# A hybrid encoder layer on one core: TensorE's expert code as a hardware loop of fourteen passes instead of fourteen written-out copies

## The chip, the cores and the metric

The kernel runs on one core of a Trainium2 chip, in one launch. The metric is the device time of the run in microseconds (us), lower is better. Each engine (TensorE, called PE in the profile; VectorE, DVE; ScalarE, ACT; GpSimd, POOL; SyncE, SP) has a sequencer of its own, which reads that engine's instruction stream and holds it at semaphore waits.

## The reference

One encoder layer is applied to 1024 prompt tokens and 256 sample tokens with shared weights, all in float32: a normed projection, differential attention beside a Hyena branch, a gated merge, cross-attention into 256 memory tokens, and then the part that matters here, a mixture of 16 experts in which each expert picks its tokens:

```python
def expert_choice_ffn(h, w_router, w_gate, w_up, w_down):
    ...
    aff = jax.nn.softmax((xt @ w_router).astype(F32), axis=-1)
    g, idx = lax.top_k(aff.T, cap)
    xe = xt[idx]
    he = jax.nn.silu(jnp.einsum('ecd,edf->ecf', xe, w_gate)) * jnp.einsum('ecd,edf->ecf', xe, w_up)
    ye = jnp.einsum('ecf,efd->ecd', he, w_down) * g[..., None].astype(h.dtype)
    y = jnp.zeros((T, D), h.dtype).at[idx.reshape(-1)].add(ye.reshape(-1, D))
```

Each expert takes 128 prompt rows and 32 sample rows, has a gate, an up and a down matrix of 1024 x 1024, and adds its rows, scaled, into the residual. A final RMS norm follows.

## The kernel before

The kernel is written engine by engine: each engine has one block with its instructions in an order laid out by hand, and the engines meet only at named semaphores. A wait is `eng.wait_ge(sem, value)`; the values count up over the whole program, so those of the expert stage are linear in the expert's number `e`: `kept(e, h, n)` is `14 * e + 7 * h + n`, `w_summed(e, c, n)` is `24 * e + 8 * c + n`, `silu_done`, `summed` and `xet_done` are made alike.

In the expert stage, the last third of the program, the five engines do this:

- SP loads the weights of the next expert in three pairs of 2 MB transfers (`expert_pairs`, L655), a pair as soon as its buffers are free. It does so in a loop of its own, `with sp.Fori(1, NE) as e` (L673).
- POOL gathers the expert's token rows and scatters the results, in `pool.Fori(1, NE - 1)` (L861).
- DVE and ACT form sums of weight blocks and of token blocks, copy partial products out of PSUM, apply SiLU, and scale. Both do so in `Fori(1, NE - 1)` loops (L3105 and L2195) for experts 1 to 14; experts 0 and 15 are written out.
- PE does the products. The matrices are cut in 2 x 2 blocks and multiplied in seven products in the manner of Strassen. The piece of work is `unit` (L1631 is its matmul): 16 matmuls in the program, each of which stands in the trace as two, so 32 matmuls and 32 weight loads, on four 32-column groups of the array. `gate_up(e, h, ...)` is nine units for each half `h`, `down(e)` nine more, and between them stand 20 transposes (`turn_half` L1614, `turn_slots` L1604 and L1609, `turn_quarters` L1619). `expert(e, first)` strings these together.

PE's block calls `expert` in a Python loop, `for e in range(1, NE - 1)`, so that fourteen copies of the expert's code stand in PE's stream, with every semaphore value a constant. Counted in the code, one copy of `expert(e, False)` has 53 calls of `wait` (L892 is the line of the helper). What PE does in one copy differs from what it does in the next in these 53 values alone: no tile or address depends on `e`.

At the seam between two experts the order on PE is this. The last unit but one of `down(e)` waits for `wt_sum` and for `y_out` at `e * DYS + 3`; the last unit waits for `y_out` at `e * DYS + 4`. `y_out` is counted by DVE's `y_added` (L3060). The first unit of `gate_up(e + 1, 0)` then waits for `w_in_0`, `xet_ready` and `y_act` at `(e + 1) * DYA - 1`, which ACT counts (L2161); its second unit waits for the next count of `y_act`, its third among others for `y_out` at `(e + 1) * DYS`. The first unit of `down` waits for four semaphores: `w_in_2`, `he_ready`, `gate_silu` and `gu_kept`.

Of the kernel before, what the change touches and what calls it, by code (L numbers as in the profile page):

```python
# [32 lines left out]
NE, FF = 16, 1024  # L33
# [117 lines left out]
def encoder_kernel(nc, a, out_p, out_s):  # L151
# [10 lines left out]
    with ExitStack() as ctx:  # L162
# [721 lines left out]
        def _(pe):  # L884
# [863 lines left out]
            def expert(e, first):  # L1748
                gate_up(e, 0, first, MID)
                gate_up(e, 1, first, LATE)  # L1750
                wait("gu_sum", summed(e, 1, LATE, "hb"))
                turn_half(1)
                turn_slots(e + 1, False)
                down(e)

            turn_slots(0, True)
            expert(0, True)
            for e in range(1, NE - 1):
                expert(e, False)
            last_e = NE - 1  # L1760
            gate_up(last_e, 0, False, MID)
# [1436 lines left out]
```

## Time and profile before

| what | value |
|---|---|
| time, median of 3 runs | 2653.6 us (2653.22 to 2653.66) |
| the profiled execution, its own time | 2653.22 us |
| its span, first to last instruction | 2651.4 us |
| granted TensorE clock, mean | 0.984 |
| PE busy | 2538.1 us, 96% of the span |
| DVE busy | 1505.1 us, 57% |
| ACT busy | 681.0 us, 26% |
| POOL busy | 459.5 us, 17% |

The span leaves out 1.8 us of the execution's own time, the part before the first and after the last instruction. Times of rows are counted from the span's start. The busy time counts only instructions that work on data; what a sequencer does by itself (register arithmetic, branches, waits that stand as an instruction of their own, issue of a DMA) is marked with a q behind the engine's name (PEldq, DVEq, ACTq, SPq) and is not in it. PE is the matmul stream and PEld the weight loads that run beside it.

### The profile page before, as it was taken

The page shows a single profiled execution, that of the slowest core. Times are in us where ns is not written, and L with a number is a line of the kernel's source. Part 1 is how long each engine was busy: PE and PEld are TensorE (multiplying, and loading weights), DVE is VectorE, ACT ScalarE, POOL GpSimd, SP SyncE. Part 2 cuts the span into 40 slices and gives each one's busy share as a digit, 9 for nine tenths or more (in the row PEclk, how much of TensorE's full clock was granted, in tenths as well). Part 3 has the DMA queues.
Part 4 walks back from the last instruction along what each step waited for, and adds up shares of the span by engine and source line. Part 5 has one row for each costly group of instructions (what it writes and reads, how often), then busy time and mean ns, then how long its engine had stood idle before and what let it go on. Part 6 is the DMA issues. An engine that isn't in the chain of part 4 may idle for free.

```text
span 2651.4 us, 49015 instructions
## 1 busy us (share of the span) xinstructions
PE 2538.1 (96%) x20567; PEld 1566.4 (59%) x20567; DVE 1505.1 (57%) x2280; ACT 681.0 (26%) x1674; POOL 459.5 (17%) x397
## 2 busy tenths in 40 slices
PE   7999899999989999999999999994999999999997
PEld 4554455765567777774467468443655655655653
DVE  5556825166775112133440025357888888888885
ACT  3120000144452110101211013111333333333333
POOL 0120103200000100123020001120233233233231
PEclk9999999999999999999999999996999999999998
DMA  5010202000000101012111300135878778878876
GB/s 161 27 57 0 93 9 79 1 1 17 1 24 25 48 24 48 24 64 111 32 32 32 127 32 1 64 143 190 279 267 298 279 267 297 280 267 297 280 267 245
DMA packets 190047, 317.53 MB, mean 120 GB/s; under 512 B 6122, under 2 KB 69951, under 8 KB 189216
## 3 DMA queue, kind: packets, MB, share of 16 engines
q1 hardware_dynamic: 181952, 292.87, 31.5%
q0 software_dynamic: 7904, 21.76, 3.2%
q8 instruction: 162, 2.65, 0.4%
q14 instruction: 29, 0.24, 0.0%
HBM read 288.40 MB, written 26.21 MB: 119 GB/s over the span
## 4 chain that ended last, share of the span: by engine, by line
PE 88%; DVE 8%; ACT 1%; issue 1%; DMA 1%; SPq 0%; POOL 0%; POOLq 0%; DVEq 0%; ACTq 0%
PE banks L1631 27%; PE banks L888 25%; PE banks L1219 9%; PE banks L1079 5%; PE banks L1391 5%; PE banks L1308 5%; PE banks L1484 4%; PE banks L1099 2%; PE banks L1155 2%; DVE arena L2419 2%; PE banks L904 1%; PE banks L1114 1%; PE banks L1614 1%; DMA arena<-in_w_exp_up 1%; DVE arena L2964 1%
## 5 line engine op out<-in xcount | busy, mean ns | idle before, releaser
L888 PE MATMUL banks<-arena 128*128 128x128 f32 (+2 forms) x2934 | 769.9, 422 | 20.5 <-ACT arena L1820 8.0
L1631 PE MATMUL banks<-arena 128*32 128x256 f32 x13536 | 742.6, 380 | 3.2 <-DVE arena L2943 1.9
L888 PEld LDWEIGHTS banks<-arena 128*128 128x128 f32 x2934 | 491.9, 191 | 313.8 <-issue 262.4
L1631 PEld LDWEIGHTS banks<-arena 128*32 128x32 f32 x13536 | 437.1, 110 | 294.2 <-issue 11.4
L2964 DVE TENSOR_TENSOR arena<-arena 128x1024 f32<-128x1024 f32 x370 | 455.5, 1255 | 21.1 <-PE banks L1631 10.8
L721 POOL TENSOR_TENSOR arena<-arena 128x512 f32<-128x512 f32 (+2 forms) x124 | 184.2, 1499 | 1278.5 <-DMA arena<-in_w_br_hyena 569.0
L1219 PE MATMUL banks<-arena 128*128 128x320 f32 x896 | 243.2, 432 | 0.5 <-ACT arena L1932 0.5
L1219 PEld LDWEIGHTS banks<-arena 128*128 128x128 f32 x896 | 169.8, 190 | 70.4 <-ACT arena L1932 1.0
L2089 ACT ACTIVATE arena<-banks 64x256 f32<-64x256 f32 x224 | 84.4, 377 | 279.7 <-PE banks L1631 279.7
L1079 PE MATMUL banks<-arena 128*128 128x512 f32 (+1 forms) x384 | 142.9, 522 | 2.5 <-DVE arena L2459 2.5
L2990 DVE TENSOR_TENSOR arena<-banks,arena 64x256 f32<-64x256 f32 x224 | 95.3, 426 | 55.3 <-ACT arena L2089 46.3
L1308 PE MATMUL banks<-arena 128*128 128x512 f32 x280 | 122.6, 593 | 0.7 <-ACT arena L1976 0.7
L1391 PE MATMUL banks<-arena 128*128 128x320 f32 x448 | 121.0, 433 | 0.5 <-ACT arena L2009 0.5
L2519 DVE TENSOR_REDUCE att<-banks 128x1 f32<-128x1024 f32 (+1 forms) x80 | 81.4, 1059 | 64.1 <-PE banks L1099 64.1
L1882 ACT ACTIVATE arena<-banks,att 128x1024 f32<-128x1024 f32 (+1 forms) x80 | 78.8, 986 | 124.7 <-DVE att L2519 124.7
L1391 PEld LDWEIGHTS banks<-arena 128*128 128x128 f32 x448 | 85.0, 190 | 36.7 <-ACT arena L2009 1.0
L1079 PEld LDWEIGHTS banks<-arena 128*128 128x128 f32 x384 | 70.8, 191 | 55.4 <-issue 52.5
L1484 PE MATMUL banks<-arena 128*128 128x512 f32 x224 | 98.3, 593 | 0.0
L811 POOL TENSOR_TENSOR arena<-arena 128x256 f32<-128x256 f32 x15 | 15.4, 1029 | 427.3 <-ACT arena L2124 427.3
L1308 PEld LDWEIGHTS banks<-arena 128*128 128x128 f32 x280 | 52.2, 190 | 61.8 <-issue 60.3
L1099 PE MATMUL banks<-arena 64*128 64x512 f32 (+1 forms) x288 | 72.6, 619 | 12.4 <-ACT arena L1882 11.7
L2643 DVE TENSOR_TENSOR arena<-arena,banks 128x512 f32<-128x512 f32 x40 | 27.5, 687 | 88.9 <-PE banks L888 88.9
(285 smaller groups left out, 2259.3 us busy)
## 6 DMA issues: line engine op xcount, KB each, us to landing
arena<-in_w_exp_gate SPq DMA_DIRECT2D x32, 2048.0 KB, 9.1
arena<-in_w_exp_up SPq DMA_DIRECT2D x32, 2048.0 KB, 14.3
arena<-in_w_exp_down SPq DMA_DIRECT2D x32, 2048.0 KB, 17.9
arena<-in_w_in SPq DMA_DIRECT2D x36, 512.0 KB, 4.1
arena<-in_x_prompt SPq DMA_DIRECT2D x8, 1024.0 KB, 8.4
residual_rows<-arena SPq DMA_DIRECT2D x10, 512.0 KB, 2.6
normed_rows<-arena SPq DMA_DIRECT2D x10, 512.0 KB, 2.6
arena<-residual_rows SPq DMA_DIRECT2D x5, 1024.0 KB, 12.2
```

What stands on the lines that cost most here:

```text
L721: done.inc(pool.tensor_tensor(out, l, r, op))
L888: last = pe.matmul(out, l, r, start=(n == 0), stop=(n == len(pairs) - 1))
L1079: last = pe.matmul(PS[:, job_bank(h, j), n * cn:(n + 1) * cn], WQK[h][part][:, k, :], UT[:, k, c0:c0 + cn], start=(k == 0), stop=(k == KD ...
L1099: last = pe.matmul(PS[:, 2 * c + n // 512, 0:m], q[half, tiles[i]], k[half, k0 + n:k0 + n + m], start=True, stop=True, tile_position=(c * ...
L1219: last = pe.matmul(PS[:, 3 * (g % 2) + bank, 0:GN], l[:, k, :], r[:, k, :], start=(k == 0 and which in (G1, G2, G5)), stop=(k == 3), skip_ ...
L1308: last = pe.matmul(PS[:, bank, :], l[:, k, :], r[:, k, :], start=(k == 0 and which in (G1, G2, G5)), stop=(k == 3), skip_group_check=which ...
L1391: last = pe.matmul(PS[:, 3 * (g % 2) + bank, 0:GN], l[:, k, :], r(k), start=(k == 0 and which in (G1, G2, G5)), stop=(k == 3), skip_group_ ...
L1484: last = pe.matmul(PS[:, bank, :], l[:, k, :], r[k] if which == G7 else r[:, k, :], start=(k == 0 and which in (G1, G2, G5)), stop=(k == 3 ...
L1631: last = pe.matmul(PS[CS * o:CS * (o + 1), bank, 0:256], lhs[:, k, :], r[:, k, rhs], start=(start and k == 0), stop=(k == 3), tile_positio ...
L2089: act.activation(KEPT7[n][rows, :], PS[side, 6 + (n % 2 if n < 6 else 0), 0:256], ACT.Copy).then_inc(sem["gu_kept"], 1)
L2964: dve.tensor_tensor(out[:, ks, :], l[:, ks, :], r[:, ks, :], ALU.subtract).then_inc(sem["wt_sum"], 1)
L2990: dve.tensor_tensor(dst, src, KEPT7[n][rows, :], ALU.add).then_inc(sem["gu_sum"], 1)
```

## The change

PE's loop over the experts 1 to 14 becomes a hardware loop on PE alone. The code of `expert` is emitted once, the loop's register `e` counts from 1 to 14, and each of the 53 waits takes its value from a register that is worked out from `e`. The order of matmuls, transposes and waits on PE stays, and no other engine's code changes.

```diff
             turn_slots(0, True)
             expert(0, True)
-            for e in range(1, NE - 1):
+            with pe.Fori(1, NE - 1) as e:
                 expert(e, False)
             last_e = NE - 1
             gate_up(last_e, 0, False, MID)
```

## Rows read from the trace of the kernel before

**Rows 1.** The page: span, busy time by engine, and two instruction queues.
```profile
span 2651.4 us, 49015 instructions
PE 2538.1 (96%) x20567; PEld 1566.4 (59%) x20567; DVE 1505.1 (57%) x2280; ACT 681.0 (26%) x1674; POOL 459.5 (17%) x397
...
q8 instruction: 162, 2.65, 0.4%
q14 instruction: 29, 0.24, 0.0%
```
**Rows 2.** The page: the chain that ended last, by engine.
```profile
PE 88%; DVE 8%; ACT 1%; issue 1%; DMA 1%; SPq 0%; POOL 0%; POOLq 0%; DVEq 0%; ACTq 0%
```
**Rows 3.** Busy time in windows: one expert each, then fifteen experts.
```profile
core 0: us, PE busy (x) PEld busy (x) DVE busy (x) ACT busy (x) POOL busy (x), PEclk, DMA share, GB/s
...
1884.70:1934.50 49.80, 49.79 (x892) 29.91 (x888) 43.37 (x60) 19.32 (x54) 15.02 (x15) 1.00 0.82 282
...
1834.90:2581.60 746.70, 744.84 (x13228) 448.02 (x13224) 647.64 (x883) 289.99 (x809) 217.89 (x217) 1.00 0.82 283
```
**Rows 4.** Groups of instructions in one expert's window, 1884.7 to 1934.5.
```profile
L1631 PE MATMUL banks<-arena 128*32 128x256 f32 x872 | 47.9, 379 | 0.0
...
L1631 PEld LDWEIGHTS banks<-arena 128*32 128x32 f32 x868 | 27.9, 110 | 18.6 <-issue 0.3 <-DVE arena L2964 0.2
```
**Rows 5.** PE's separate wait instructions (L892): whole program, one expert, the seam.
```profile
L892 PEldq EVENT_SEMAPHORE  x516: 51/51/5592, 12.3 to 2617.4; - x172
...
L892 PEldq EVENT_SEMAPHORE  x18: 51/51/51, 1887.0 to 1933.4; - x18
...
L892 PEldq EVENT_SEMAPHORE  x2: 51/51/51, 1929.7 to 1933.4; - x2
```
**Rows 6.** Timeline around the seam between experts 1 and 2.
```profile
1929.20 0.49 DVE L3060 SCALAR_TENSOR_TENSOR arena<-banks,gnow,arena 64x256 f32<-64x256 f32 x1
...
1931.00 0.49 DVE L3060 SCALAR_TENSOR_TENSOR arena<-banks,gnow,arena 64x256 f32<-64x256 f32 x1
...
1932.92 0.47 ACT L2161 ACTIVATE arena<-banks,gnow 64x256 f32<-64x256 f32 x1 [1.25 <-PE banks L1631]
...
1934.65 0.47 ACT L2161 ACTIVATE arena<-banks,gnow 64x256 f32<-64x256 f32 x1 [1.26 <-PE banks L1631]
```
**Rows 7.** Timeline before the first unit of down, expert 1.
```profile
1917.31 0.60 ACT L2105 ACTIVATE arena<-banks 128x512 f32<-128x512 f32 x1 [0.25 <-PE banks L1614]
...
1917.98 0.41 PE L1609 MATMUL banks<-ident_sb,arena 128*128 128x128 f32 x2
1918.33 5.39 PE L1631 MATMUL banks<-arena 128*32 128x256 f32 x96
```
**Rows 8.** ACT's loop (L2195) in a window around the first seam: duration ns, first and last start.
```profile
L2195 ACTq FUSED_REGOPS  x2: 50/50/50, 1884.9 to 1935.0; - x2
...
L2195 ACTq COMPARE_BRANCH  x1: 45/45/45, 1934.7 to 1934.7; - x1
```
**Rows 9.** The same for DVE's loop (L3105).
```profile
L3105 DVEq FUSED_REGOPS  x2: 63/63/63, 1885.0 to 1935.2; - x2
...
L3105 DVEq ALU_OP  x1: 40/40/40, 1934.8 to 1934.8; - x1
L3105 DVEq COMPARE_BRANCH  x1: 63/63/63, 1934.8 to 1934.8; - x1
```
**Rows 10.** Register arithmetic ahead of waits in those loops, all passes.
```profile
L2156 ACTq ALU_OP  x84: 35/35/38, 1920.3 to 2576.7; - x84
...
L2989 DVEq ALU_OP  x182: 40/40/40, 1888.3 to 2563.3; - x182
```
**Rows 11.** DMA issues: sizes and median us from issue to landing.
```profile
residual_rows<-arena SPq DMA_DIRECT2D x10, 512.0 KB, 2.6
...
arena<-in_lambda_q POOLq DMA_DIRECT2D x2, 32.0 KB, 3.5
```
**Rows 12.** SP's weight transfers around the seam.
```profile
1916.80 0.37 SPq L655 DMA_DIRECT2D arena<-in_w_exp_gate  x1
1917.27 0.53 SPq L655 DMA_DIRECT2D arena<-in_w_exp_up  x1
1934.64 1.71 SPq L655 DMA_DIRECT2D arena<-in_w_exp_down  x2
...
arena<-in_w_exp_up SPq DMA_DIRECT2D x32, 2048.0 KB, 14.3
```

## Prediction

> **What bounds the kernel now.** I read the page first. PE is busy for 96% of the span [rows 1], and the chain that ended last runs over PE for 88% of it [rows 2]. The stage that the diff touches is tighter still. A window of one expert lasts 49.80 us and PE is busy in 49.79 of them, and over fifteen experts in 744.84 of 746.70 us, at the full granted clock [rows 3]. So in this stage no wait of PE's is left to shorten, and whatever makes PE late by a microsecond makes the end late by a microsecond. DVE has 6.4 us of room per expert and ACT 30 [rows 3]. One unit is 32 matmuls, and 872 recorded matmuls fill 47.9 us [rows 4], 0.055 us each, so a unit is about 1.75 us of work.
>
> The second thing to read is how PE's sequencer stands to its array. Of the 53 waits of an expert, 18 stand as instructions of their own, 51 ns each [rows 5], 0.9 us in all, and yet the array is not idle: the sequencer runs ahead and hides them. How far ahead decides this case.
>
> The third is where the instructions come from. Queue q8 moved 2.65 MB in 162 packets, 16.4 KB each [rows 1]. PE ran 20,567 matmuls, 20,567 loads and 516 waits [rows 1, 5], 41,650 instructions; that is 63.6 bytes per instruction and one packet per 257. I read q8 as PE's code, streamed in as it runs. The packets took 0.4% of 16 engines' span: 0.004 x 16 x 2651.4 / 162 = 1.05 us each. Queue q14 moved 0.24 MB [rows 1], by the same 63.6 bytes some 3,800 instructions, while the other engines ran 4,351 counted ones besides their register work [rows 1]. They ran more than was fetched, so their loops turn without fetching their code again. Their bodies are small, though: DVE does 60 and ACT 54 counted instructions per expert, against PE's 892 + 888 [rows 3]. PE's body is 892 + 888 + 18 instructions, 114 KB, seven packets.
>
> **The change, part by part.**
>
> (a) *Thirteen taken branches.* The pass count is 14, so PE jumps back 13 times. Where the code is at hand the jump is cheap: ACT's branch starts at 1934.7 and the loop's first register operation at 1935.0 [rows 8], DVE's at 1934.8 and 1935.2 [rows 9], so 0.3 to 0.4 us, and neither engine stops work for it.
>
> (b) *The code at the jump's target.* Seven packets back, the loop's first instructions may be gone, and then PE's sequencer must wait for a fetch. No row shows such a wait. From below it costs nothing (the body is still there, as in the other engines' loops), and the packet alone is 1.05 us. From above the dearest small transfer on the page bounds it, 3.5 us from issue to landing for 32 KB [rows 11]. A fetch is an issue and a landing, and the nearest is the shortest such row, 2.6 us [rows 11]; I take 2.6.
>
> (c) *What covers it.* The sequencer can't come to the branch before the last unit's wait is met, that is when DVE's L3060 of 1931.00 ends, 1931.49 [rows 6]. The last unit then still has to run: ACT's L2161, which waits for its end, starts at 1934.65 [rows 6], and less the 0.38 us of a matmul [rows 4] the last one began at 1934.25. So there are 1934.25 - 1931.49 = 2.76 us of array work behind which the jump can hide, if PE's queue takes a whole unit. It did take much: the wait instruction at 1929.7 [rows 5] ran as L3060 ended at 1929.69 [rows 6], a unit before that unit's work was due. From the 2.76 go the jump (0.3), and the first unit's three wait values with the loop's own register operation, four operations of 35 to 63 ns [rows 8 to 10] with a like time between them, 0.3. About 0.15 goes for reading the 64 instructions of the last unit and for handing over the first of the next, an estimate with no row behind it. 2.0 us are left. With 2.6 for the fetch PE's array stands still for 0.6 us at each jump: 13 x 0.6 = 7.8 us. The ends are 0 (fetch of 1.05) and 1.5 us (3.5), that is 0 to 19.5 us. If the cover were gone, because PE finishes its queue before it jumps, each jump would cost 2.6 + 0.3 + 0.3 = 3.2 us, 13 x 3.2 = 42.
>
> The transfers don't get in the way at that moment. The last pair before the seam is issued at 1917.27 and lands some 14.3 us later, 1931.6, and the next goes out at 1934.64 [rows 12].
>
> The Trainium skill (Runtime: NRT & Kernel Launch, Instruction fetch mechanics) says that instructions are prefetched in sequence in 16 KiB blocks, and that a taken branch to a block outside the two-block window waits for a fetch. The packet size of q8 agrees; the wait itself no row before can show. The same section gives PE 128 KiB of instruction memory, 2048 instructions; were all of that kept for a jump back, the body would fit and (b) would cost nothing, which is the first rival.
>
> (d) *53 register-valued waits in place of constants.* The other loops show what this adds: about one register operation per wait (84 in 14 passes at one line of ACT, 182 at one of DVE), 35 to 40 ns [rows 10]. 53 of them at 0.04 to 0.1 us with the gap between two are 2 to 5 us of sequencer time per expert, next to 50 us of array work that it leads; they hide as the 0.9 us of [rows 5] does. They show only where the sequencer has just been released by a late count and several values follow before the next matmul. The place is the first unit of down. ACT's L2105 ends at 1917.91, the transposes after it start at 1917.98 and the unit at 1918.33 [rows 7], and four waits stand there, of which two follow the one that was late. One to two tenths of a microsecond might show. I take 0.1 x 14 = 1.4 us, ends 0 and 2.8. If a register-valued wait kept the sequencer from reading on, it would show at each unit; the DVE and ACT rows, busy through their branches, speak against it.
>
> (e) *What it gives back.* PE loads 115 KB of code less per expert if the body stays, which is 7 packets; the transfers have 18% of free time in the stage and PE waits for none of them [rows 3, 4], so nothing. The idle that could go is the "issue" part of the weight loads, 0.3 us per expert [rows 4], at most 14 x 0.3 = 4.2 us.
>
> **Sum.** 7.8 + 1.4 = 9.2 us on 2653.22, the profiled execution's own time [the table], which is within 0.4 us of the median of the runs: 2662.4, told as 2663.
>
> **Rivals.** What a measurement of this kernel can tell from no change is about 0.2%, 5.3 us.
>
> *Hidden or resident.* Either the fetch is nearer 1.05 us plus a short request and fits into the 2.0 us, or the body is still there as in the other engines' loops. For it: the 2.76 us of work behind the last wait. It decides at a fetch of 2.0 + 5.3/13 = 2.4 us; below that the kernel is not measurably slower. The time would be 2653 to 2658.
>
> *Two fetches in a row.* After the jump only one packet's worth is there, and the loop's head need not stand at its start; if the rest of it is used up before the next packet lands, PE stops again. It would take a fetch at the long end, 3.5 us: 1.5 for the first and up to 0.5 for the second, 13 x 2.0 = 26, at most 2682. Against it: half a packet is 128 instructions, 64 matmuls, 3.5 us of array work.
>
> *No cover.* The jump waits until the queue is drained, or the queue holds less than a unit: +35 to +55, 2688 to 2708. Against it: ACT and DVE branch while their last instruction still runs [rows 6, 8, 9].
>
> *Faster.* Only by (e), at most 4.2 us and less than can be told.
>
> **How the numbers follow.** My forecast, a partly hidden fetch, 2658.5 to 2671: 0.42. Hidden or resident, 2652.5 to 2658.5: 0.33, of which 0.10 is for a resident body. Long or double fetches, 2671 to 2686: 0.13. No cover, above 2686: 0.09. Measurably faster: 0.03. The range leaves out the last two: 2652.5 to 2686. Slower by more than 0.2% is above 2658.9: 0.62; within 0.2%: 0.35; faster: 0.03.
>
> **What would show it.** Right, step by step: ahead of the first unit of each pass from the second on, PE's matmuls show an idle time of about 0.6 us that falls to "issue" or to PE's sequencer, and nowhere else within the pass; the period goes from 49.8 to about 50.5 us; q8 still moves about 2.65 MB, as each pass fetches the body again (if the body stays, q8 falls towards 1 MB and the idle time is nil, and then (b) is wrong). Register operations appear on PE at the waits' line, about 53 per pass of 35 to 60 ns. What would make the prediction wrong is a fetch well away from 2.6 us, a queue shorter than a unit, or register-valued waits that stall PE at every unit, which would lengthen every unit above 1.75 us and not the seam alone.

## The result: 5% slower, and the profile after

The changed kernel takes 2786.7 us (median of 4 runs, 2782.67 to 2790.04), the kernel before 2653.41 us in the same comparison. The ratio is 1.0502, 95% interval 1.0484 to 1.0521: 133.3 us slower. The forecast was 2663 us, the range 2652.5 to 2686. The sign was right and the size off by a factor of fourteen (9.6 us forecast). For 13 jumps back, 133.3 us are 10.25 us each.

First the page of the changed kernel, the lines that answer [rows 1] and [rows 2]:

```profile
span 2782.8 us, 49450 instructions
...
PE 2574.6 (93%) x20567; PEld 1565.4 (56%) x20567; DVE 1501.6 (54%) x2280; ACT 680.1 (24%) x1674; POOL 429.5 (15%) x397
...
PEclk9999999999999999999999999889999998999999
...
q8 instruction: 189, 3.10, 0.5%
...
PE 85%; DVE 8%; issue 4%; ACT 1%; DMA 1%; SPq 0%; POOL 0%; POOLq 0%; DVEq 0%; ACTq 0%
```

The span grew by 131.4 us. PE's busy time grew by 36.5 us for the same 20,567 matmuls, against 2538.1 in [rows 1], so part of the loss is slower matmuls and not idle time. The chain has 4% of "issue" where there was 1%, and the code queue q8 moved 189 packets instead of 162: a loop that exists once in memory was fetched more often than fourteen written-out copies.

Next, who waited on PE, from the first seam to the last (us in total, times, longest):

```profile
PE banks L1631 <- issue: 94.5, 26, 5.5
```

Twenty-six idle times, two for each jump, together 94.5 us. With the 36.5 us of slower matmuls that is 131.0 of the 131.4 us. The timeline of PE and its loads shows both of a jump (start, duration; idle time in brackets):

```profile
1927.65 2.99 PE L1631 MATMUL banks<-arena 128*32 128x256 f32 x52
...
1933.00 1.06 PE L1631 MATMUL banks<-arena 128*32 128x256 f32 x12 [2.36 <-issue]
...
1939.26 6.05 PE L1631 MATMUL banks<-arena 128*32 128x256 f32 x76 [5.20 <-issue]
```

The array stops, does 12 matmuls with their loads, and stops again for longer. The loop's own instructions (L1758) and the waits' (L892) on PE's sequencer, with min/median/max in ns:

```profile
L1758 PEldq COMPARE_BRANCH  x14: 83/3358/3842, 1929.3 to 2711.7; - x14
...
L892 PEldq ALU_OP  x462: 32/32/42, 1883.1 to 2708.1; - x154
...
L892 PEldq FUSED_REGOPS  x140: 37/37/51, 1879.6 to 2696.4; - x140
```

The thirteen taken branches last 3.3 to 3.8 us, mean 3.47; the one not taken lasts 83 ns. On ACT a taken branch is 45 ns [rows 8]. The last view is busy time in windows: a whole pass, and in it the part behind the second idle time.

```profile
1929.30:1989.20 59.90, 52.33 (x892) 29.75 (x884) 43.24 (x61) 19.28 (x55) 12.71 (x15) 0.94 0.69 234
...
1936.00:1942.80 6.80, 3.54 (x36) 1.71 (x40) 0.31 (x1) 0.38 (x1) 3.63 (x6) 0.50 1.04 289
1942.80:1989.20 46.40, 46.40 (x824) 27.12 (x820) 39.58 (x56) 18.29 (x52) 6.77 (x7) 1.00 0.64 230
```

A pass takes 59.9 us against 49.80 in [rows 3]. From 1936.0 to 1942.8 the granted clock is 0.50, that is 1.2 instead of 2.4 GHz: TensorE had been idle twice just before, and the first matmuls after the idle time run at half speed. The DMA column is the other thing to see: in that stretch the 16 engines are full (1.04), in the rest of the pass they are at 0.64.

### The profile page after: what moved, and what is told of

It reads as the page before. It is cut to its first block, busy times and chain, and to the rows that moved or that the text cites. A ratio compares the mean times of both kernels' runs of the same rounds, so it can differ in the third digit from the quotient of the medians.

```text
span 2782.8 us, 49450 instructions
## 1 busy us (share of the span) xinstructions
PE 2574.6 (93%) x20567; PEld 1565.4 (56%) x20567; DVE 1501.6 (54%) x2280; ACT 680.1 (24%) x1674; POOL 429.5 (15%) x397
## 4 chain that ended last, share of the span: by engine, by line
PE 85%; DVE 8%; issue 4%; ACT 1%; DMA 1%; SPq 0%; POOL 0%; POOLq 0%; DVEq 0%; ACTq 0%
PE banks L1631 27%; PE banks L888 24%; PE banks L1219 9%; PE banks L1079 5%; PE banks L1391 4%; PE banks L1308 4%; PE banks L1484 3%; PE banks L1099 2%; PE banks L1155 2%; DVE arena L2419 2%; PE banks L904 1%; PE banks L1114 1%; PE banks L1614 1%; DMA arena<-in_w_exp_up 1%; DVE arena L2964 1%
## 5 line engine op out<-in xcount | busy, mean ns | idle before, releaser
L1631 PE MATMUL banks<-arena 128*32 128x256 f32 x13536 | 782.9, 391 | 98.2 <-issue 94.5
```

What stands on the lines that cost most here:

```text
L1631: last = pe.matmul(PS[CS * o:CS * (o + 1), bank, 0:256], lhs[:, k, :], r[:, k, rhs], start=(start and k == 0), stop=(k == 3), tile_positio ...
```

## The experiments

Eleven kernels ran. "First" and "second" are the two idle times of a jump. A block is the code that one packet of q8 brings, 256 instructions in 16.4 KB, and the head is the loop's first instruction.

**1. The register-valued waits without the jump.** The experts are written out again, and the register is raised in straight code.

```diff
-            with pe.Fori(1, NE - 1) as e:
-                expert(e, False)
+            r = pe.alloc_register("expert_no")
+            pe.reg_mov(r, 1)
+            for _ in range(1, NE - 1):
+                expert(pe.snap(r, min_val=1, max_val=NE - 2), False)
+                pe.reg_add(r, r, 1)
```

> Edit: the fourteen experts are written out again, but each wait still takes its value from a register that is raised by one per expert; there is no jump. Theory (the jumps cost it all): two idle times per pass vanish, the time goes back to the kernel before, 2653 to 2657 us. Rival (53 register-valued waits slow PE's sequencer): a good part of the 133 us stays, 2700 us or more, spread over all units of an expert.

Measured: 2652.66 us, ratio 0.9996 (0.9987 to 1.0006). The same 462 and 140 register operations stand on PE at L892, and an expert takes what it took before:

```profile
L892 PEldq ALU_OP  x462: 32/32/42, 1883.1 to 2573.0; - x154
```
```profile
1934.50:1984.30 49.80, 49.79 (x892) 29.89 (x885) 43.35 (x60) 19.34 (x55) 15.10 (x16) 1.00 0.81 281
```

Register-valued waits cost nothing measurable here; the jump costs it all.

**2. The loop's head at the start of a block of code.**

```diff
-            with pe.Fori(1, NE - 1) as e:
+            with nc.Fori(1, NE - 1, engines=[mybir.EngineType.PE], head_slot={mybir.EngineType.PE: 0}) as e:
```

> Edit: the hardware loop stays, only its first instruction is placed at the start of a 256-instruction block of code. Theory (the second idle time, 4.8 us, is the fetch of the next block, which is not yet asked for when the few instructions left in the first block are used up): it vanishes, the first, 2.5 us per jump, stays, and less work runs at half clock: 2685 to 2715 us. Rival (after a jump the next block is never asked for ahead, or the second idle time comes from loaded transfers alone): the idle time moves but stays, 2760 us or more.

Measured: 2714.07 us, ratio 1.0228 (1.0211 to 1.0245). The theory held, 2685 to 2715 us was expected. The second idle time is gone:

```profile
PE banks L1631 <- issue: 38.6, 13, 3.3
```

Thirteen idle times, 2.97 us each, under taken branches of 3.98 us. PE is busy for 24.0 us longer than before, 1.85 us per jump: the clock is at half for a shorter while. 60 of the 133 us are left.

**3. The prefetch hint for the closing branch**, the head where the change put it.

```diff
+            with nc.Fori(1, NE - 1, engines=[mybir.EngineType.PE], hint_back_edge=True) as e:
```

> Edit: the loop's place stays as in the changed kernel, and a prefetch hint for the closing branch stands as the first instruction of each pass. Theory: the branch instruction falls from 3.4 us to about 0.1 us and the first idle time vanishes, the second stays: 2715 to 2755 us. Rival (the hinted block is thrown out again before the branch, a whole body later): nothing changes, 2787 us.

Measured: 2656.9 us, ratio 1.0011 (1.0001 to 1.0021). My theory missed: it left the second idle time standing, and both are gone at all thirteen jumps. The loop's lines, the code queue, and a pass:

```profile
L1758 PEldq BRANCH_PREFETCH_HINT  x14: 31/31/45, 1882.9 to 2530.3; - x14
...
L1758 PEldq COMPARE_BRANCH  x14: 80/216/253, 1932.7 to 2579.9; - x14
...
q8 instruction: 72, 1.18, 0.2%
```
```profile
1932.70:1982.50 49.80, 49.79 (x892) 29.91 (x888) 43.33 (x61) 19.30 (x55) 15.08 (x15) 1.00 0.80 279
```

The branch takes 0.2 us and q8 moves 72 packets. By the packet records of the trace no pass after the first fetched any code. The body, some 1817 instructions or 8 blocks, stays in PE's instruction memory. So it fits, and something in the unhinted loop pushes it out. The changed kernel moved 189 - 72 = 117 packets more, 9 for each of the 13 jumps: its 8 blocks and one besides.

The hint has one price. One idle time is left on PE, 2.7 us, and it lies behind the last pass, where the loop is left:

```profile
PE banks L1631 <- issue: 2.7, 1, 2.7
```

There the packet with the next code starts only 1.6 us after the branch that is not taken has ended. It fits the 2.8 us by which this kernel is slower than the one before, which the interval leaves between 0.3 and 5.6.

**4. Both.** The diff is those of 2 and 3 together.

> Edit: both, the head at the start of a block and the prefetch hint. Theory: both idle times vanish and with them the half clock, 2653 to 2665 us. Rival (jumping itself costs several us beyond the fetches): at least 13 x 2 us stay, 2680 us or more.

Measured: 2653.59 us, ratio 1.0003 (0.9993 to 1.0013). No price of the jump itself is left. Nor does PE stop at the loop's end: with the head at a block's start some 230 instructions of the last block stand behind the loop, against 2 or 3 in experiment 3.

**5 and 6. Two experts per pass**, without and with the hint: 6 jumps, a body of 3632 instructions that touches 16 blocks.

```diff
+            with pe.Fori(1, NE - 1, 2) as e:
+                expert(e, False)
+                expert(e + 1, False)
```

> Edit: the loop takes two experts per pass, so PE jumps back 6 times instead of 13, over a body twice as long. Theory (a fixed price of 10.2 us per jump: the jump's own fetch, the next block's, and the half clock after them): 2653 + 6 x 10.2 = 2714 us, 2705 to 2725. Rival (the price grows with the body, or lies in the passes and not in the jumps): 2740 us or more.

> Edit: two experts per pass, and the prefetch hint. With one expert per pass the hint took the price away and PE's instruction queue moved 72 packets in place of 189, so there the body stayed in PE's instruction memory. Theory A (what the hint does is to keep the loop from being pushed out by code beyond its end): a body of 14 blocks can't stay, the hint does not help, 2700 to 2725 us. Theory B (the hint fetches the target ahead of the jump, whatever was kept): about 2655 to 2665 us, with about 160 packets or more.

Measured: 2715.82 us (1.0241, 1.0223 to 1.0258) and 2708.72 us (1.0208, 1.0189 to 1.0228). The first is 61.6 us over its own before, 10.3 us for each of 6 jumps: the price is the jump's. That it is the same 10.3 us is in part luck, as its parts moved in the profiled execution: 3.32 us for the first idle time, 4.38 for the second and 2.0 for the slower matmuls, where the changed kernel has 2.46, 4.81 and 2.8. In the second the branch is shorter, but the array still stops twice, 1.45 and 4.10 us in the mean. The branches of the two:

```profile
L1758 PEldq COMPARE_BRANCH  x7: 83/4332/4556, 1977.8 to 2638.7; - x7
```
```profile
L1758 PEldq COMPARE_BRANCH  x7: 88/2137/2477, 1985.6 to 2636.8; - x7
```

So the hint of experiment 3 worked above all by what it kept (theory A). It also starts the target's fetch earlier, which theory A did not have. By the packet records of experiment 5 two packets follow one another around each branch, that of the block behind the loop and then, 1.1 us after the branch's start, the target's. In experiment 6 there is one, the target's, 0.2 us before the branch's start, and the branch ends some 2 us sooner (2.28 against 4.33 us in the mean). A packet's record does not name its block, so this is read from the order; the counts agree, 17 packets per pass in the mean without the hint and 16 with it. The hint puts the target in the place of the block behind.

**7. The head in the middle of a block**, `head_slot={PE: 128}`.

> Edit: the loop's head stands in the middle of a block, with 128 instructions left in it, where the changed kernel has about 28 and the placed one 256. Theory (the next block comes a fixed 6.5 us after the branch ends, wherever the head stands): the second idle time is 6.5 - 0.35 - 128 x 0.027 = 2.7 us, between 5 (28 left) and 0 (256 left), and the time lies between 2714 and 2787, near 2750 us. Rival (the next block is asked for at the branch and only 28 instructions are too few): no second idle time, about 2714 us.

Measured: 2729.93 us, ratio 1.0284 (1.0263 to 1.0305). The second idle time is 1.2 us in the mean of 13, from 0.16 to 2.40, not the 2.7 us expected; the time lies between those of the other two heads, 20 us below the forecast. The direction is shown (28 instructions left: 4.81 us; 128: 1.2; 256: none). What the arithmetic left out is the clock. These are the 62 matmuls between the two idle times, at the first jump and at the third:

```profile
1940.90:1946.20 5.30, 5.30 (x62) 2.76 (x63) 1.65 (x2) 0.38 (x1) 4.68 (x5) 0.68 1.04 375
...
2052.10:2055.70 3.60, 3.60 (x62) 2.01 (x63) 1.19 (x2) 0.38 (x1) 2.81 (x4) 1.00 1.04 399
```

At seven jumps they take 5.3 us, as part of them runs at half clock, and the second idle time is 0.42 us in the mean; at the other six they take 3.6 us, and it is 2.0. It ends 5.8 to 6.4 us after the branch does, in the changed kernel 5.8 to 6.9, so a next block that comes some 6 us after the branch, wherever the head stands, fits both.

**8. Where the limit is: seven loops of transposes** at PE's start, three passes each, while no weights move.

```diff
+            for turns, slot, hint in ((832, 0, False), (960, 0, False), (1088, 0, False),
+                                      (832, 0, True), (960, 0, True), (1088, 0, True), (832, 200, False)):
+                with nc.Fori(0, 3, engines=[mybir.EngineType.PE], hint_back_edge=hint,
+                             head_slot={mybir.EngineType.PE: slot}) as _:
+                    for _t in range(turns):
+                        pe.transpose(PS[:, 4, 0:P], ident[:, :], ident[:, :])
```

> Edit: the kernel before, with seven loops of transposes of the identity matrix put at PE's start, three passes each, while no weights are transferred; their results are not used. Bodies of 1664, 1920 and 2176 instructions at a block's start (7, 8 and 9 blocks of 256), each without and with the hint, and 1664 with the head 56 instructions before a block's end. Theory (8 blocks are held, and without the hint one block beyond the loop's end is fetched and pushes the oldest out): the branch takes 0.2 to 0.4 us for 7 blocks, 3 us or more for 8 and 9 without the hint; with the hint 0.2 to 0.3 us for 7 and 8. Rival (only two blocks are held, and the hint fetches ahead): 3 us or more for all three without the hint.

One run, 4834.22 us, read for its branches and packets alone. The branches of each loop in that order, each in a window of its own (the first window also catches the entry of the second loop, 313 ns; one value of each loop, 76 to 88 ns, is the branch not taken):

```profile
L897 PEldq COMPARE_BRANCH  x4: 76/220/313, 99.8 to 281.6; - x4
...
L897 PEldq COMPARE_BRANCH  x3: 79/3293/3545, 386.2 to 599.2; - x3
...
L897 PEldq COMPARE_BRANCH  x3: 79/3505/3686, 718.0 to 959.2; - x3
...
L897 PEldq COMPARE_BRANCH  x3: 80/226/254, 1050.1 to 1231.7; - x3
...
L897 PEldq COMPARE_BRANCH  x3: 80/216/228, 1338.4 to 1548.0; - x3
...
L897 PEldq COMPARE_BRANCH  x3: 88/363/372, 1670.8 to 1908.4; - x3
...
L897 PEldq COMPARE_BRANCH  x3: 79/3605/3849, 1999.2 to 2184.9; - x3
```

Without the hint 7 blocks turn at 0.2 us, 8 and 9 blocks cost 3.3 to 3.7. With the hint 8 blocks turn at 0.2 too. With the hint 9 blocks, of which the theory said nothing, turn at 0.36 to 0.37. The last loop is the first one's body, 1664 instructions, with its head at slot 200, so that it touches 8 blocks instead of 7: 3.6 to 3.8 us. Size and blocks touched part here, and the blocks touched decide. By the packet records of the trace, the loops of 7 blocks and the hinted one of 8 fetched nothing in their second and third pass, and the unhinted one of 8 fetched 9 packets in each: its 8 blocks and one beyond the end. The theory held: eight blocks are kept, and the block behind the loop, fetched ahead on entering the last one, pushes out the first, which the jump then needs, and so on round. The hinted loop of 9 blocks also fetched 9 packets in each pass, its own and none beyond; the last of them, by its place in the order the target's, starts 6.5 to 7 us before the branch, so the target has landed when the jump comes. Not kept, but fetched in time, costs next to nothing either. In experiment 6 the loop ends after some 20 instructions of its last block, and that start was too late.

**9 and 10. The down weights later.** SP issues those 4 MB only when PE is four units into the next expert: 9 in the changed kernel, 10 in the kernel before.

```diff
                     if not first and n == 2:
-                        sp.wait_ge(sem["dn_mm"], e * DN)
+                        sp.wait_ge(sem["gu_mm"], GU * e + 4)
```

> Edit: the changed kernel, but SP issues the 4 MB of down weights only when PE has done the fourth unit of the next expert, after the place of the second idle time. Theory (the second idle time is so long because the fetch of the next block runs into those transfers; in the probe, with no transfers about, its packet started 0.6 us after the branch ended, in the changed kernel 4.1 us after): the second idle time falls from 4.8 to about 2.0 us and less work runs at half clock, 2735 to 2755 us. Rival (the delay belongs to the jump, not to the load): 2787 us, idle times as before.

> Edit: the same later issue of the down weights in the kernel before, experts written out. Control for the last one: the load of 15 us is needed some 30 us later, so 2653 us, within 0.2%. If it is slower, the later issue has a price of its own that must be taken off.

Measured: 2760.47 us (1.0408, 1.039 to 1.0425) and 2709.57 us (1.0216, 1.0199 to 1.0233). The control failed as a control: DVE sums blocks of the down weights in the middle of the next expert, before PE reads them, and the trace of 10 has it waiting for them:

```profile
DVE arena L2964 <- DMA arena<-in_w_exp_down: 48.3, 13, 4.9
```

SP issues them there some 7 us behind the seam (1947.47 for a seam at 1940.6), and DVE stands still for them by 1961.7. The 56 us of 10 can't be taken off 9, though: in 9 the same waits of DVE are 8.3 us in all, and PE waits for DVE once, 2.2 us. Its idle times answer the question, as they lie ahead of that wait:

```profile
1939.25 1.37 PE L1631 MATMUL banks<-arena 128*32 128x256 f32 x12 [2.36 <-issue]
1942.17 3.21 PE L1631 MATMUL banks<-arena 128*32 128x256 f32 x28 [1.56 <-issue]
```

The first idle time is as it was, the second fell from 4.81 to 1.83 us in the mean of 13, where 2.0 was expected. The next block's packet starts 0.77 us after the branch ends, against 3.80 us with the transfers in flight. Of the 4.81 us 2.98 are contention with the down weights, and 1.83 us stay without it. The time of 9 is 5 us above the expected band because the slower matmuls did not become fewer. The first jump of 9 in its stretch at half clock, the columns as before:

```profile
1939.90:1946.70 6.80, 5.24 (x48) 2.17 (x48) 1.26 (x2) 0.38 (x1) 5.68 (x7) 0.50 0.73 111
```

It is as long as in the changed kernel, 6.8 us, but PE works in 5.24 of them instead of 3.54. So PE is busy for 45.1 us more than in the kernel before, where the changed kernel has 36.5.

**11. The real loop made one block shorter.** Head at a block's start, no hint, and the sample unit of gate and of up does two of its four k-steps, so part of the sample rows' product is left out. The line of the loop is that of experiment 2.

```diff
-            def unit(signal, left, right):
-                for k in range(4):
+            def unit(signal, left, right, ks=(0, 1, 2, 3)):
+                for k in ks:
...
-                            unit("gu_mm", (5, True, xs1, b11, (a_cols, b_cols)), (6, True, xs2, b21, (a_cols, b_cols)))
+                            unit("gu_mm", (5, True, xs1, b11, (a_cols, b_cols)), (6, True, xs2, b21, (a_cols, b_cols)), (0, 1))
```

> Edit: the loop's head at a block's start, no hint, and the two sample units of gate and up do only two of their four k-steps (part of the sample rows' product is left out), so that the body falls from some 1817 to 1753 instructions and from 8 blocks to 7. Theory (without a hint a body of 7 blocks stays, one of 8 does not, as in the probe): branches of 0.2 to 0.3 us, no idle time at the seam, about 72 packets on PE's instruction queue, and a time of 2653 less 15 experts' two half units of 0.86 us, about 2628 to 2632 us. Rival (size is not what decides in this kernel): branches of 3.7 us, 189 packets, near 2690 us.

Measured: 2636.39 us, ratio 0.9936 (0.9916 to 0.9956).

```profile
L1758 PEldq COMPARE_BRANCH  x15: 76/208/318, 1880.2 to 2565.0; - x15
...
q8 instruction: 71, 1.16, 0.2%
...
PE banks L1614 <- DVE arena L3007: 12.7, 15, 0.9
```

Branches of 0.2 us and 71 packets with no hint. The time is 4 us above the expected band since PE, with less work ahead of the first transposes, now waits there for DVE. 1753 instructions turn for nothing where 1817 cost over 4 us a jump with the same head (experiment 2).

## Why the prediction was wrong, step by step

**What bounds the kernel** held: each microsecond of stop on PE came out as one at the end (94.5 + 36.5 of 131.4).

**(a) and (d)**, the branch itself and the register-valued waits, held. A branch to code that is there takes 0.2 us on PE. (d), taken at 1.4 us in all, is within the noise of zero (experiment 1), with 43 register operations per pass instead of the 53 forecast.

**(b) The fetch at the target** was taken at 2.6 us, between 1.05 and 3.5. The branch that waits for it takes 3.47 us in the mean of 13, less 0.2 for the branch itself 3.3, and in the probe, with no other traffic, 3.3 to 3.5 for 8 blocks, less the same 0.2. That is near the upper end and not the nearest row. The shortest issue-to-landing of a data transfer was the wrong neighbour. By the packet records 1.0 us passes from the branch's start to its packet, about 1 us in the packet, and the branch ends 1.4 us after that.

**(c) The cover** was the term that failed first. I took 2.76 us of array work, "if PE's queue takes a whole unit", and 2.0 us of it usable. The branch's length less the first idle time is what was covered: 3.47 - 2.46 = 1.0 us, the same in experiment 2 (3.98 - 2.97) and 5 (4.33 - 3.32). When the branch starts, at 1929.3, 20 matmuls of the last unit have not begun, not 32, and the last of them starts 1.0 us later. The wait instruction at 1929.7 [rows 5], which I read as proof of a long lead, shows a lead of about 1 us over the unit it belongs to, and that is all there was. First idle time: 0.6 forecast, 2.46 measured, 13 x 1.86 = 24 us of the miss. That "the queue holds less than a unit" stood in the rival of no cover, with 0.09; its +35 to +55 us fit the 32 us of the first idle times only roughly, and the rest of the 133 us is none of its terms.

**The second fetch** stood among the rivals at 0.5 us and a chance of 0.13, dismissed with "half a packet is 128 instructions". The head stood some 28 instructions before the end of its block, and only 12 loads and 12 matmuls ran before PE stopped for 4.81 us: 62 us of the miss, the largest term. The body, counted as seven packets, touches 8 blocks from that head; one of 7 stays without the hint (experiment 11). My sentence that the transfers don't get in the way held for the first fetch alone; the second falls into the down weights that SP issues at 1930.70, right at the seam; 2.98 of the 4.81 us are theirs (experiment 9).

**The clock** was in no step: 36.5 us. The rows give it at either level: 46.40 us for 824 matmuls at a clock of 1.00, 0.056 us each as before, and 3.54 us for 36 at 0.50, 0.098 us each.

**(e) and resident.** "If the body stays, q8 falls towards 1 MB": it did, in experiments 3, 4 and 11, and not in the change. I set 0.10 on a resident body and had no row for the capacity. The Trainium skill's figure of 2048 instructions for PE (Runtime: NRT & Kernel Launch, Instruction fetch mechanics) agrees with the probe: 8 blocks of 256 stay, given the hint. What the same section says of a window of two blocks does not agree: the unhinted loop of 7 blocks turned in 0.2 us without a packet, and the measurement decides. The step between the two, that one block ahead is fetched and counts against the eight, is why this loop, 8 blocks long, costs as if nothing were kept.

**What stays open:** where on its way the next block's fetch is held up when the down weights move (its packet starts 3.80 us after the branch's end instead of 0.77), and what decides at which jumps of experiment 7 the clock falls between the two idle times.

## What to carry to other kernels

Before rolling PE's code into a loop, count its instructions in blocks of 256, from the block that holds the head to the one that holds the branch: up to 7 turn for free, and 8 do so with the back-edge hint, which costs a late fetch of 2.7 us once if the loop ends at a block's end. Beyond that the jump is cheap only if the hinted fetch has time: 9 blocks with the hint turned in 0.36 us in the probe, 16 blocks with it still cost 9 us per jump (experiment 6). The second stop comes from a head close to a block's end. With this change written as a loop with the hint, and its head at a block's start, the code is 72 packets instead of 162 at the same time, so the loop is no gain in time either way, only in size.

A stall on a bound PE is paid more than once: here 7.27 us of idle time per jump made PE's matmuls take 2.8 us longer at half clock. And when something is made late, ask what runs at the new moment: the second fetch fell on a transfer that had nothing to do with it.

## What the runs showed of the hardware that was not expected

A taken branch on PE to code that is gone takes 3.3 to 4.6 us without the hint, against 0.2 us to code that is there; the upper values (3.98 in the mean of experiment 2, 4.33 in experiment 5) come where the packet of the block behind the loop was still under way. The lead of PE's sequencer at the branch was worth 1.0 us of matmuls in each of the three loops. And moving 4 MB of weights by some 7 us, with 30 us until I thought they were used, cost 56 us (experiment 10).
